# Layer 0's expert scores: one 512-column matmul for two 256-column ones, with the halves joined on VectorE

## The chip, the cores and the metric

The kernel runs on one Trainium2 chip, as one program on 8 cores. Each core works on its own share of the tokens in some stages and on all of the tokens of its group in others; the cores exchange nothing. The time is device microseconds of the slowest core, and lower is better. The matmuls work on float32 numbers that are split in two, a high and a low part in the type float32r, so that each product of matrices is made of three: high by high, high by low and low by high.

## The reference, cut to what matters

Two trunk layers, and in each a product-key expert retrieval (`peer`). Every token picks 16 experts in each of 8 heads. An expert is a row of `u_tab` and a row of `v_tab`.

```python
def one(xt):
    ...
    g = jax.nn.softmax(sc, axis=-1).astype(xt.dtype)
    ue = u_tab[ids]
    ve = v_tab[ids]
    a = jax.nn.gelu(jnp.einsum('thkd,td->thk', ue, xt))
    return jnp.einsum('thk,thkd->td', g * a, ve)
```

In layer 0 every core needs all 256 tokens of its group. It doesn't gather rows there: it computes the score of every token with every one of the 16384 experts, takes the gelu, multiplies by a gate that is zero where the token did not pick the expert, and multiplies the result with all of `v_tab`. The change is in this stage.

## The kernel before, in words

The stage is the function `experts`. It walks over the experts in 128 blocks (`E = NK = 128`) of 128 experts each, and block e goes through these steps. The buffers that are named have two slots, e % 2, unless it says otherwise.

- SyncE loads 128 rows of u (four DMAs of 128 KB) and 128 rows of v (one DMA of 512 KB) into rings of 5 slots. ScalarE's queue issues a DMA of 128 KB for the gates of the block four ahead, into a ring of 8.
- VectorE turns u in blocks of 32 x 32 (`turn_u`, L2362, a STREAM_TRANSPOSE of 1024 elements per partition).
- ScalarE copies the turned u to float32r, which makes `u_hi` (`u_part`, L2324). VectorE subtracts it from u, which makes `u_lo` (`u_rest`, L2367).
- TensorE computes the scores of 128 experts with 256 tokens (`score`): for each of 8 slices k of the 1024 channels, three matmuls of 256 columns through `product` (L230: h_hi by u_hi, L231: h_lo by u_hi, L232: h_hi by u_lo). All 24 add up in one half of a PSUM bank, `ps_act[e % 2]`. The first operand in the code is the stationary one, which is loaded ahead of each matmul.
- ScalarE takes the gelu of the 256 columns from PSUM (L2330). VectorE multiplies it by the gate (L2377, "weigh" below). ScalarE copies the product to `w_hi` (L2339), VectorE makes `w_lo` (L2383).
- ScalarE copies the rows of v to `v_hi` (L2347), VectorE makes `v_lo` (L2386).
- TensorE adds the block to the output (`add`, L230 to L232 with `expert_acc`): 12 matmuls of 512 columns.

The order on each engine is written out by hand, and semaphores bind the engines. TensorE alternates: `score(s + 2)`, then `add(s)`. ScalarE and VectorE each walk through turns; the turn of block e takes the gelu of block e, but works on u of blocks further ahead:

```python
def turn(s):                       # VectorE, e = s + 1
    turn_u(s + 4)
    ...                            # weigh block e, after gelu_done of e
    u_rest(s + 3)
    ...                            # w_lo of e after w_high, v_lo of e after v_high
```

ScalarE's turn is: gelu of e (after `scored`), `u_hi` of e + 2, `w_hi` of e (after `weighed`, and after `summed`, which says that add(e - 2) is done with the slot), the gate DMA, `v_hi` of e. TensorE's score(e) waits for `u_low` of e and for the gelu of e - 2, which frees the PSUM slot; add(e) waits for `w_low` and `v_low` of e. In the last blocks there is no u left to prepare: block 124's turn has the last transpose, block 125's the last `u_rest`.

The operands h_hi and h_lo are the normed tokens in two parts, in two SBUF tensors of 1024 x 3 columns each in layer 0; other stages use them as well.

Of the kernel before, what the change touches and what calls it, by code (L numbers as in the profile page):

```python
# [21 lines left out]
F32R = mybir.dt.float32r  # L22
U32 = mybir.dt.uint32
ALU = mybir.AluOpType
# [143 lines left out]
def sbuf(nc, name, shape, dt=F32):  # L168

    return nc.sbuf_tensor(f"{name}_{nc.next_id()}", shape, dt)  # L170
# [2095 lines left out]
def experts(nc, b, a, l, gates_out, u_in, v_in, g_in):  # L2266
# [7 lines left out]
    with ExitStack() as ctx:  # L2274
# [13 lines left out]
        whi, wlo = sb("w_hi", [P, 2, TOK], F32R), sb("w_lo", [P, 2, TOK], F32R)  # L2288
        acc = ps("expert_acc", [P, SLOT_TILES * 2, 512])
        pa = ps("ps_act", [P, 2, 512])  # L2290
        with stage(nc, "u_turned", "u_high", "u_low", "scored", "gelu_done", "weighed", "w_high",
                   "w_low", "v_high", "v_low", "summed", "last_summed", "gated", "added",
                   also=[*u_in, *v_in, *g_in, *gates_out]) as (
                u_turned, u_high, u_low, scored,
                gelu_done, weighed, w_high, w_low, v_high, v_low, summed, last_summed, gated, added), nc.Block() as block:
            @block.sync
            def _(sp):
# [20 lines left out]
            @block.scalar  # L2318
            def _(act):
                def u_part(e):  # L2320
                    act.wait_ge(u_turned, e + 1)
                    if e >= 2:
                        act.wait_ge(scored, e - 1)
                    act.activation(uhi[:, e % 2, :], u_t[:, e % 2, :], ACT.Copy).then_inc(u_high, 1)  # L2324

                def turn(s):
                    e = s + 1
                    if e < E:
                        act.wait_ge(scored, e + 1)
                        act.activation(act_out[:, e % 2, :], pa[:, e % 2, 0:TOK], ACT.Gelu_apprx_tanh)\  # L2330
                            .then_inc(gelu_done, 1)
                    if s + 3 < E:
                        u_part(s + 3)
                    if e < E:
                        act.wait_ge(weighed, e + 1)
                        if e >= 2:

                            act.wait_ge(summed, e - 1)
                        act.activation(whi[:, e % 2, :], wt[:, e % 2, :], ACT.Copy).then_inc(w_high, 1)  # L2339
                        ahead = e + GATE_RING // 2  # L2340
                        if GATE_RING <= ahead < E:
                            if ahead % 32 == 0:

                                act.wait_ge(gates_out[ahead // 32], GATES_OUT)
                            load_gates(b, act, ahead, g_in)
                        act.wait_ge(v_in[e % ROW_RING], 16 * (e // ROW_RING + 1))
                        act.activation(vhi[:, e % 2, :], v[:, e % ROW_RING, :], ACT.Copy).then_inc(v_high, 1)  # L2347

                u_part(0)
                u_part(1)  # L2350

                act.wait_ge(gates_out[0], GATES_OUT)
                for s in range(-1, E - 1):
                    turn(s)

            @block.vector
            def _(dve):
                def turn_u(e):
                    dve.wait_ge(u_in[e % ROW_RING], 64 * (e // ROW_RING + 1))
                    if e >= 2:  # L2360
                        dve.wait_ge(u_low, e - 1)
                    dve.transpose(u_t[:, e % 2, :].rearrange("p (k m c) -> p m k c", m=4, c=32),  # L2362
                                  u[:, e % ROW_RING, :].rearrange("p (m k c) -> p m k c", m=4, c=32)).then_inc(u_turned, 1)

                def u_rest(e):
                    dve.wait_ge(u_high, e + 1)
                    dve.tensor_tensor(ulo[:, e % 2, :], u_t[:, e % 2, :], uhi[:, e % 2, :].bitcast(F32), ALU.subtract)\  # L2367
                        .then_inc(u_low, 1)

                def turn(s):  # L2370
                    e = s + 1
                    if s + 4 < E:
                        turn_u(s + 4)
                    if e < E:
                        dve.wait_ge(gelu_done, e + 1)
                        dve.wait_ge(g_in[e % GATE_RING], 16 * (e // GATE_RING + 1))
                        dve.tensor_tensor(wt[:, e % 2, :], act_out[:, e % 2, :],  # L2377
                                          g[:, e % GATE_RING].rearrange("p t n -> p (t n)"), ALU.mult).then_inc(weighed, 1)
                    if s + 3 < E:
                        u_rest(s + 3)  # L2380
                    if e < E:
                        dve.wait_ge(w_high, e + 1)
                        dve.tensor_tensor(wlo[:, e % 2, :], wt[:, e % 2, :], whi[:, e % 2, :].bitcast(F32),  # L2383
                                          ALU.subtract).then_inc(w_low, 1)
                        dve.wait_ge(v_high, e + 1)
                        dve.tensor_tensor(vlo[:, e % 2, :], v[:, e % ROW_RING, :], vhi[:, e % 2, :].bitcast(F32),  # L2386
                                          ALU.subtract).then_inc(v_low, 1)

                turn_u(0)
                turn_u(1)  # L2390
                u_rest(0)
                u_rest(1)
                turn_u(2)
                for s in range(-1, E - 1):
                    turn(s)
                for t in range(SLOT_TILES):
                    dve.wait_ge(last_summed, t + 1)
                    dve.tensor_tensor(gx[:, t, :], acc[:, 2 * t:2 * t + 2, :].rearrange("p c n -> p (c n)"),
                                      b.gate[l][:, 1, :], ALU.mult).then_inc(gated, 1)
                for t in range(SLOT_TILES):  # L2400
                    dve.wait_ge(gated, t + 1)
                    dve.tensor_tensor(b.x[:, t, :], b.x[:, t, :], gx[:, t, :], ALU.add).then_inc(added, 1)

            @block.tensor
            def _(pe):
                def score(e):
                    pe.wait_ge(u_low, e + 1)
                    if e >= 2:
                        pe.wait_ge(gelu_done, e - 1)
                    for k in range(KD):  # L2410
                        c = slice(k * P, k * P + P)
                        last = product(pe, pa[:, e % 2, 0:TOK], uhi[:, e % 2, c], ulo[:, e % 2, c],
                                       b.hhi[:, k, 0:TOK], b.hlo[:, k, 0:TOK], k == 0, k == KD - 1)
                    last.then_inc(scored, 1)

                def add(e):
# [185 lines left out]
def program(nc, a):  # L2602
    RETIRED.clear()
    with ExitStack() as ctx:
# [30 lines left out]
        for l in range(DEPTH):  # L2635
            qtiles = queries_of(l)
            NQ = len(qtiles)
            tiles = sorted({0, 1, *qtiles})
            with sbuf(nc, "h_hi", [P, KD, len(tiles) * P], F32R) as b.hhi, \
                    sbuf(nc, "h_lo", [P, KD, len(tiles) * P], F32R) as b.hlo:  # L2640
                with sbuf(nc, "y", [P, max(NQ * NB * BW, rotated_columns(l))]) as b.turn_scratch, \
                        sbuf(nc, "log_gamma", [P, 8]) as b.lg, sbuf(nc, "log_gamma_pairs", [P, 2, H // 2]) as b.lgp:

# [92 lines left out]
```

## Time and profile before

| what | value |
| --- | --- |
| median of 3 runs | 2036.42 us (2035.28 to 2084.12) |
| the profiled execution, its time | 2027.23 us |
| the same execution, span of the slowest core (core 4) | 2025.7 us |
| spans of the 8 cores | 2005.6 to 2025.7 us |
| TensorE busy | 1685.7 us, 83% of the span |
| VectorE busy | 1376.7 us, 68% |
| ScalarE busy | 793.8 us, 39% |

The span runs from the first to the last instruction of a core. Busy times overlap between engines. The average over the span mixes stages with different limits, so what the stage of the change costs is read from windows of it. On the slowest core the stage runs from about 726 us (first score) to about 1453 us (last add). Times in rows are microseconds from the start of the span on core 4, unless marked ns. A row of a timeline gives an instruction's start, its duration, its engine and line, what it writes and reads, and in brackets how long the engine was idle before it and whom it waited for. PE is TensorE, DVE is VectorE, ACT is ScalarE, and a q behind an engine's name is its instruction queue. Many small SBUF tensors of this stage lie in one buffer that was made for the gates, which is why `gates_tile` stands in rows for the turned u, the gelu's output and the weighed product; the line tells which it is.

### The profile page before, as it was taken

How to read it: one execution, taken by the hardware profiler on the slowest of the kernel's cores; microseconds unless marked ns; L12 is line 12 of the kernel's file. 1: busy time of each engine (PE TensorE's matmuls, PEld its weight loads, DVE VectorE, ACT ScalarE, POOL GpSimd, SP SyncE). 2: the span in 40 equal slices, each digit the busy share in tenths (PEclk: the TensorE clock that was granted, in tenths of full speed). 3: DMA queues.
4: the chain of work that ended last, by engine and by line, in shares of the span. 5: the costliest groups of instructions: out<-in, count | busy, mean ns of one | idle time of the engine just before them, and what ended most of it. 6: DMA issues, size and time to landing. Idle time of an engine off the chain costs nothing. (4 is left out here: it accounts for less than half of the span.)

```text
span 2025.7 us, 24778 instructions; the slowest of 8 cores (2005.6 to 2025.7 us)
## 1 busy us (share of the span) xinstructions
PE 1685.7 (83%) x8860; PEld 1366.1 (67%) x8860; DVE 1376.7 (68%) x2323; ACT 793.8 (39%) x1194; POOL 339.8 (17%) x298
## 2 busy tenths in 40 slices
PE   2688777987895869999999999999979668546997
PEld 2566655766854759999999999999767556432332
DVE  5478655784798957777777777777556557594433
ACT  2222453323305745555555555554344356321001
POOL 0270020001606600000000000000031110034553
PEclk7788977897887979999999999999979969777999
DMA  8897324974630699999888888887275149506996
GB/s 264 211 287 226 93 95 146 295 266 82 142 113 1 180 259 250 260 235 232 211 211 210 210 212 211 211 211 190 51 231 180 48 144 304 175 14 197 328 330 238
DMA packets 264411, 392.74 MB, mean 194 GB/s; under 512 B 23937, under 2 KB 173729, under 8 KB 264161
## 3 DMA queue, kind: packets, MB, share of 16 engines
q1 hardware_dynamic: 215249, 319.27, 57.3%
q0 software_dynamic: 16400, 56.16, 8.6%
q10 hardware_dynamic: 32640, 15.74, 4.0%
q8 instruction: 71, 1.16, 0.3%
q14 instruction: 51, 0.42, 0.1%
HBM read 371.43 MB, written 21.71 MB: 194 GB/s over the span
## 5 line engine op out<-in xcount | busy, mean ns | idle before, releaser
L230 PE MATMUL ps_act<-h_hi,u_hi 128*128 128x256 f32 x1024 | 291.0, 284 | 18.6 <-DVE u_lo L2367 18.6
L244 ACT ACTIVATE w_high<-w_raw 128x2048 fp32r<-128x2048 f32 x93 | 177.6, 1913 | 293.5 <-PE proj_acc L232 144.5
L231 PE MATMUL ps_act<-h_lo,u_hi 128*128 128x256 f32 x1024 | 291.3, 284 | 0.0
L232 PE MATMUL ps_act<-h_hi,u_lo 128*128 128x256 f32 x1024 | 291.2, 284 | 0.0
L254 DVE TENSOR_TENSOR w_low<-w_raw,w_high 128x2048 fp32r<-128x2048 f32 x86 | 202.1, 2357 | 73.6 <-PE proj_acc L232 36.9
L254 POOL TENSOR_TENSOR w_low<-w_raw,w_high 128x2048 fp32r<-128x2048 f32 x7 | 33.7, 4814 | 1169.7 <-ACT w_high L244 1169.7
L230 PEld LDWEIGHTS ps_act<-h_hi,u_hi 128*128 128x128 f32 x1024 | 197.7, 193 | 23.9 <-DVE u_lo L2367 19.0
L2386 DVE TENSOR_TENSOR v_lo<-gates_tile,v_hi 128x1024 fp32r<-128x1024 f32 x128 | 156.8, 1225 | 81.4 <-ACT v_hi L2347 81.4
L230 PE MATMUL expert_acc<-v_hi,w_hi 128*128 128x512 f32 x512 | 200.9, 392 | 0.2 <-DVE v_lo L2386 0.2
L231 PEld LDWEIGHTS ps_act<-h_lo,u_hi 128*128 128x128 f32 x1024 | 197.7, 193 | 4.9
L231 PE MATMUL expert_acc<-v_lo,w_hi 128*128 128x512 f32 x512 | 200.7, 392 | 0.0
L232 PE MATMUL expert_acc<-v_hi,w_lo 128*128 128x512 f32 x512 | 199.2, 389 | 0.0
L232 PEld LDWEIGHTS ps_act<-h_hi,u_lo 128*128 128x128 f32 x1024 | 197.7, 193 | 0.0
L230 PE MATMUL proj_acc<-w_high,h_hi 128*128 128x512 f32 x296 | 126.2, 426 | 52.8 <-DVE w_low L254 31.4
L2362 DVE STREAM_TRANSPOSE gates_tile<-gates_tile 128x1024 f32<-128x1024 f32 x128 | 158.3, 1238 | 12.6 <-PEq L2123 12.6
L2367 DVE TENSOR_TENSOR u_lo<-gates_tile,u_hi 128x1024 fp32r<-128x1024 f32 x128 | 156.7, 1225 | 1.3 <-ACT u_hi L2324 1.0
L2324 ACT ACTIVATE u_hi<-gates_tile 128x1024 fp32r<-128x1024 f32 x128 | 134.8, 1053 | 10.6 <-DVE gates_tile L2362 10.5
L2347 ACT ACTIVATE v_hi<-gates_tile 128x1024 fp32r<-128x1024 f32 x128 | 135.5, 1058 | 2.4 <-issue 0.6
L2517 DVE CUSTOM_DVE_ANT_0 products<-u_rows,ps_token 128x1024 f32<-128x1024 f32 x52 | 63.5, 1221 | 101.4 <-DMA u_rows<-peer_u_in,expert_ids 94.9
L2339 ACT ACTIVATE w_hi<-gates_tile 128x256 fp32r<-128x256 f32 x128 | 53.5, 418 | 189.5 <-PE expert_acc L232 187.7
L231 PE MATMUL proj_acc<-w_low,h_hi 128*128 128x512 f32 x296 | 124.0, 419 | 0.0
L232 PE MATMUL proj_acc<-w_high,h_lo 128*128 128x512 f32 x296 | 123.4, 417 | 0.0
(370 smaller groups left out, 3395.7 us busy)
## 6 DMA issues: line engine op xcount, KB each, us to landing
w_raw<-w_in_in SPq DMA_DIRECT2D x64, 1024.0 KB, 9.5
gates_tile<-peer_u_in SPq DMA_DIRECT2D x512, 128.0 KB, 4.4
gates_tile<-peer_v_in SPq DMA_DIRECT2D x128, 512.0 KB, 4.9
late_rows<-w_mod_in SPq DMA_DIRECT2D x32, 512.0 KB
next_rows<-w_mod_in SPq DMA_DIRECT2D x32, 512.0 KB
gates_tile<-gate_scratch ACTq DMA_DIRECT2D x120, 128.0 KB, 4.7
w_raw<-w_branch_in SPq DMA_DIRECT2D x12, 1024.0 KB, 7.0
proj<-w_mod_in SPq DMA_DIRECT2D x16, 512.0 KB, 8.0
```

The lines of the kernel that those rows point to most:

```text
L230: pe.matmul(out, ah, bh, start=first, stop=False, skip_group_check=True)
L231: pe.matmul(out, ah, bl, start=False, stop=False, skip_group_check=True)
L232: return pe.matmul(out, al, bh, start=False, stop=last, skip_group_check=True)
L244: act.activation(b.whi[:, n % b.spl, :], b.wraw[:, raw, :], ACT.Copy).then_inc(high, 1)
L254: dve.tensor_tensor(b.wlo[:, n % b.low_spl, :], b.wraw[:, (n + first) % RAW, :], b.whi[:, n % b.spl, :].bitcast(F32), ALU.subtract).then_i ...
L2324: act.activation(uhi[:, e % 2, :], u_t[:, e % 2, :], ACT.Copy).then_inc(u_high, 1)
L2339: act.activation(whi[:, e % 2, :], wt[:, e % 2, :], ACT.Copy).then_inc(w_high, 1)
L2347: act.activation(vhi[:, e % 2, :], v[:, e % ROW_RING, :], ACT.Copy).then_inc(v_high, 1)
L2362: dve.transpose(u_t[:, e % 2, :].rearrange("p (k m c) -> p m k c", m=4, c=32), u[:, e % ROW_RING, :].rearrange("p (m k c) -> p m k c", m=4 ...
L2367: dve.tensor_tensor(ulo[:, e % 2, :], u_t[:, e % 2, :], uhi[:, e % 2, :].bitcast(F32), ALU.subtract)\
L2386: dve.tensor_tensor(vlo[:, e % 2, :], v[:, e % ROW_RING, :], vhi[:, e % 2, :].bitcast(F32), ALU.subtract).then_inc(v_low, 1)
L2517: dve.tensor_tensor_reduce(prod[:, :], u[:, t % RING, :], xb[:, t % 2].rearrange("p c n -> p (c n)"), 1.0, 0.0, ALU.mult, ALU.add, accum_o ...
```

## The change

The tensors h_hi and h_lo become the two halves of one tensor, `h_hi_lo`. In `score`, the two matmuls that have `u_hi` as the stationary operand become one of 512 columns, with h_hi and h_lo as a moving operand in two runs of 256 columns. Its two results land side by side in a bank of PSUM: columns 0 to 255 take h_hi by u_hi, and columns 256 to 511 take h_lo by u_hi. The matmul h_hi by u_lo adds to columns 0 to 255 as before. So a score is 8 matmuls of 512 columns and 8 of 256, and its result lies in two halves.

ScalarE copies the second half from PSUM to SBUF (`rest_out`), VectorE adds the first half to it (`joined`), and ScalarE's gelu reads the sum from SBUF. The turns are laid out anew around these steps: on VectorE the new addition stands behind the transpose, and `u_rest` moves ahead of weigh. On ScalarE the copy stands where the gelu was, and the gelu follows behind `u_hi`. The PSUM slot is now free after `joined`. The new copy also waits for the weighing of block e - 2, since it writes the buffer that this one reads.

```diff
@@ scalar, turn(s) @@
                     if e < E:
                         act.wait_ge(scored, e + 1)
-                        act.activation(act_out[:, e % 2, :], pa[:, e % 2, 0:TOK], ACT.Gelu_apprx_tanh)\
-                            .then_inc(gelu_done, 1)
+                        if e >= 2:
+                            act.wait_ge(weighed, e - 1)
+                        act.activation(act_out[:, e % 2, :], pa[:, e % 2, TOK:2 * TOK], ACT.Copy).then_inc(rest_out, 1)
                     if s + 3 < E:
                         u_part(s + 3)
                     if e < E:
+                        act.wait_ge(joined, e + 1)
+                        act.activation(act_out[:, e % 2, :], act_out[:, e % 2, :], ACT.Gelu_apprx_tanh)\
+                            .then_inc(gelu_done, 1)
                         act.wait_ge(weighed, e + 1)
@@ vector, turn(s) @@
                     if s + 4 < E:
                         turn_u(s + 4)
                     if e < E:
+                        dve.wait_ge(rest_out, e + 1)
+                        dve.tensor_tensor(act_out[:, e % 2, :], act_out[:, e % 2, :], pa[:, e % 2, 0:TOK], ALU.add)\
+                            .then_inc(joined, 1)
+                    if s + 3 < E:
+                        u_rest(s + 3)
+                    if e < E:
                         dve.wait_ge(gelu_done, e + 1)
                         dve.wait_ge(g_in[e % GATE_RING], 16 * (e // GATE_RING + 1))
                         dve.tensor_tensor(wt[:, e % 2, :], act_out[:, e % 2, :],
                                           g[:, e % GATE_RING].rearrange("p t n -> p (t n)"), ALU.mult).then_inc(weighed, 1)
-                    if s + 3 < E:
-                        u_rest(s + 3)
-                    if e < E:
                         dve.wait_ge(w_high, e + 1)
@@ tensor, score(e) @@
                     if e >= 2:
-                        pe.wait_ge(gelu_done, e - 1)
+                        pe.wait_ge(joined, e - 1)
+                    halves = pa[:, e % 2, :].rearrange("p (i n) -> p i n", i=2)
                     for k in range(KD):
                         c = slice(k * P, k * P + P)
-                        last = product(pe, pa[:, e % 2, 0:TOK], uhi[:, e % 2, c], ulo[:, e % 2, c],
-                                       b.hhi[:, k, 0:TOK], b.hlo[:, k, 0:TOK], k == 0, k == KD - 1)
+                        pe.matmul(halves, uhi[:, e % 2, c], b.both[:, :, k, 0:TOK], start=(k == 0), stop=False,
+                                  skip_group_check=True)
+                        last = pe.matmul(pa[:, e % 2, 0:TOK], ulo[:, e % 2, c], b.hhi[:, k, 0:TOK], start=False,
+                                         stop=(k == KD - 1), skip_group_check=True)
                     last.then_inc(scored, 1)
@@ program @@
-            with sbuf(nc, "h_hi", [P, KD, len(tiles) * P], F32R) as b.hhi, \
-                    sbuf(nc, "h_lo", [P, KD, len(tiles) * P], F32R) as b.hlo:
+            with sbuf(nc, "h_hi_lo", [P, 2, KD, len(tiles) * P], F32R) as b.both:
+                b.hhi, b.hlo = b.both[:, 0], b.both[:, 1]
```

VectorE's queue in the middle of the stage, one turn before: L2362 is the transpose, L2377 weigh, L2367 `u_lo`, L2383 `w_lo`, L2386 `v_lo`.

```order
L2362 STREAM_TRANSPOSE gates_tile_5132<-gates_tile_5132 128x4x8x32
L2377 TENSOR_TENSOR gates_tile_5132<-gates_tile_5132 128x256
L2367 TENSOR_TENSOR u_lo<-gates_tile_5132,u_hi 128x1024
L2383 TENSOR_TENSOR w_lo<-gates_tile_5132,w_hi 128x256
L2386 TENSOR_TENSOR v_lo<-gates_tile_5132,v_hi 128x1024
```

And now, where L2366 is the transpose, L2380 the new addition, L2371 `u_lo`, L2387 weigh, L2390 `w_lo` and L2393 `v_lo`:

```order
L2366 STREAM_TRANSPOSE gates_tile_5131<-gates_tile_5131 128x4x8x32
L2380 TENSOR_TENSOR gates_tile_5131<-gates_tile_5131,ps_act 128x256
L2371 TENSOR_TENSOR u_lo<-gates_tile_5131,u_hi 128x1024
L2387 TENSOR_TENSOR gates_tile_5131<-gates_tile_5131 128x256
L2390 TENSOR_TENSOR w_lo<-gates_tile_5131,w_hi 128x256
L2393 TENSOR_TENSOR v_lo<-gates_tile_5131,v_hi 128x1024
```

Weigh stood second in the turn, and now stands fourth, behind the addition and `u_lo`.

ScalarE's queue in the middle of the stage, one turn before: L2330 is the gelu, L2324 `u_hi`, L2339 `w_hi`, L2248 the gate DMA and L2347 `v_hi`.

```order
L2330 ACTIVATE gates_tile_5132<-ps_act 128x256
L2324 ACTIVATE u_hi<-gates_tile_5132 128x1024
L2339 ACTIVATE w_hi<-gates_tile_5132 128x256
L2248 DMA gates_tile_5132<-gate_scratch 128x2x128
L2347 ACTIVATE v_hi<-gates_tile_5132 128x1024
```

And now, where L2332 is the new copy, L2337 the gelu, L2343 `w_hi` and L2351 `v_hi`:

```order
L2332 ACTIVATE gates_tile_5131<-ps_act 128x256
L2324 ACTIVATE u_hi<-gates_tile_5131 128x1024
L2337 ACTIVATE gates_tile_5131<-gates_tile_5131 128x256
L2343 ACTIVATE w_hi<-gates_tile_5131 128x256
L2248 DMA gates_tile_5131<-gate_scratch 128x2x128
L2351 ACTIVATE v_hi<-gates_tile_5131 128x1024
```

The gelu moved behind `u_hi`; `w_hi`, the DMA and `v_hi` stand in the order that they had. The table load for the gelu, once in the stage, moves with it: it stood ahead of the first L2330, and now stands between the `u_hi` of block 2 and the first gelu, L2337.

## Rows read from the trace of the kernel before

**Rows 1.** The page: busy tenths in 40 slices, TensorE and its granted clock

```profile
PE   2688777987895869999999999999979668546997
...
PEclk7788977897887979999999999999979969777999
```

**Rows 2.** Windows: window, length, busy us (count) by engine, granted clock, DMA share, GB/s

```profile
742.00:1433.00 691.00, 691.00 (x4428) 630.62 (x4427) 530.16 (x616) 345.44 (x492) 0.00 (x0) 1.00 0.90 217
```

**Rows 3.** Waits, 760 to 1430 us: who waited for whom, us in total, times, longest

```profile
ACT w_hi L2339 <- PE expert_acc L232: 175.5, 119, 1.7
ACT gates_tile L2330 <- PE ps_act L232: 156.4, 119, 1.3
DVE w_lo L2383 <- ACT w_hi L2339: 78.8, 119, 0.9
DVE v_lo L2386 <- ACT v_hi L2347: 77.8, 119, 0.9
```

**Rows 4.** Timeline, TensorE: first matmul of a score, of an add, of the next score

```profile
1003.29 0.28 PE L230 MATMUL ps_act<-h_hi,u_hi 128*128 128x256 f32 x1
...
1006.16 0.40 PE L230 MATMUL expert_acc<-v_hi,w_hi 128*128 128x512 f32 x1
...
1008.91 0.28 PE L230 MATMUL ps_act<-h_hi,u_hi 128*128 128x256 f32 x1
```

**Rows 5.** Timeline, VectorE at the stage's start, six instructions without a wait

```profile
740.10 0.38 DVE L2377 TENSOR_TENSOR gates_tile<-gates_tile 128x256 f32<-128x256 f32 x1
740.41 1.22 DVE L2367 TENSOR_TENSOR u_lo<-gates_tile,u_hi 128x1024 fp32r<-128x1024 f32 x1
741.54 0.42 DVE L2383 TENSOR_TENSOR w_lo<-gates_tile,w_hi 128x256 fp32r<-128x256 f32 x1
741.92 1.23 DVE L2386 TENSOR_TENSOR v_lo<-gates_tile,v_hi 128x1024 fp32r<-128x1024 f32 x1
743.06 1.24 DVE L2362 STREAM_TRANSPOSE gates_tile<-gates_tile 128x1024 f32<-128x1024 f32 x1
744.22 0.38 DVE L2377 TENSOR_TENSOR gates_tile<-gates_tile 128x256 f32<-128x256 f32 x1
```

**Rows 6.** Timelines, ScalarE and VectorE: weigh to w_hi to v_hi to v_lo

```profile
740.52 0.42 ACT L2339 ACTIVATE w_hi<-gates_tile 128x256 fp32r<-128x256 f32 x1 [1.75 <-DVE gates_tile L2377]
740.84 1.05 ACT L2347 ACTIVATE v_hi<-gates_tile 128x1024 fp32r<-128x1024 f32 x1
...
1014.79 0.42 ACT L2339 ACTIVATE w_hi<-gates_tile 128x256 fp32r<-128x256 f32 x1 [1.47 <-PE expert_acc L232]
1014.81 0.37 ACTq L2248 DMA_DIRECT2D gates_tile<-gate_scratch  x1
1015.22 1.06 ACT L2347 ACTIVATE v_hi<-gates_tile 128x1024 fp32r<-128x1024 f32 x1
...
1016.31 1.22 DVE L2386 TENSOR_TENSOR v_lo<-gates_tile,v_hi 128x1024 fp32r<-128x1024 f32 x1 [0.64 <-ACT v_hi L2347]
```

**Rows 7.** The tile gates_tile: two VectorE lines, durations ns min/median/max

```profile
L2386 DVE TENSOR_TENSOR v_lo<-gates_tile,v_hi x128: 1218/1225/1227, 737.8 to 1448.9; 128x1024 fp32r<-128x1024 f32 x128
...
L2398 DVE TENSOR_TENSOR gates_tile<-expert_acc,gates x2: 1224/1224/1225, 1452.0 to 1453.3; 128x1024 f32<-128x1024 f32 x2
```

**Rows 8.** Timelines, the stage's start: block 0's gelu and weigh

```profile
731.31 1.28 ACT L2330 ACT_TABLE_LOAD   x1 [5.40 <-PE ps_act L232]
...
735.25 1.05 ACT L2324 ACTIVATE u_hi<-gates_tile 128x1024 fp32r<-128x1024 f32 x1
...
735.38 0.42 DVE L2377 TENSOR_TENSOR gates_tile<-gates_tile 128x256 f32<-128x256 f32 x1 [5.93 <-ACT gates_tile L2330]
```

**Rows 9.** Timelines: v_lo of blocks 3 and 123, and the last add's first and last matmul

```profile
752.05 1.23 DVE L2386 TENSOR_TENSOR v_lo<-gates_tile,v_hi 128x1024 fp32r<-128x1024 f32 x1 [0.52 <-ACT v_hi L2347]
...
1426.57 1.23 DVE L2386 TENSOR_TENSOR v_lo<-gates_tile,v_hi 128x1024 fp32r<-128x1024 f32 x1 [0.65 <-ACT v_hi L2347]
...
1450.30 0.47 PE L230 MATMUL expert_acc<-v_hi,w_hi 128*128 128x512 f32 x1 [0.15 <-DVE v_lo L2386]
...
1452.90 0.39 PE L232 MATMUL expert_acc<-v_hi,w_lo 128*128 128x512 f32 x1
```

**Rows 10.** Timeline, TensorE in layer 0's projection, at a lower granted clock

```profile
124.22 0.63 PE L232 MATMUL proj_acc<-w_high,h_lo 128*128 128x512 f32 x1
124.64 0.63 PE L230 MATMUL proj_acc<-w_high,h_hi 128*128 128x512 f32 x1
```

More of the change, by code:

```diff
@@ L2290, in experts @@
         pa = ps("ps_act", [P, 2, 512])
-        with stage(nc, "u_turned", "u_high", "u_low", "scored", "gelu_done", "weighed", "w_high",
+        with stage(nc, "rest_out", "joined", "u_turned", "u_high", "u_low", "scored", "gelu_done", "weighed", "w_high",
                    "w_low", "v_high", "v_low", "summed", "last_summed", "gated", "added",
                    also=[*u_in, *v_in, *g_in, *gates_out]) as (
-                u_turned, u_high, u_low, scored,
+                rest_out, joined, u_turned, u_high, u_low, scored,
                 gelu_done, weighed, w_high, w_low, v_high, v_low, summed, last_summed, gated, added), nc.Block() as block:
```

## The prediction

> **What bounds the kernel now.** I read the page's slices first: TensorE is busy in nine tenths and more through the middle of the span, at full granted clock, and that middle is the stage of the change [rows 1]. The windows say the same sharply: in 691 us TensorE is busy 691, VectorE 530 and ScalarE 345, and the granted clock is 1.00, the 2.4 GHz level [rows 2]. The reader is to see that TensorE never pauses, and that VectorE, with 77% busy, looks far from the bound. The waits come next. In 119 turns, all long ones are of ScalarE and VectorE. ScalarE waits for TensorE twice a turn, 1.3 us for the score and 1.5 us for `summed`, and VectorE waits 0.7 us for `w_hi` and 0.7 us for `v_hi` [rows 3]. TensorE waits for nobody.
>
> The timeline gives the price of a matmul. A score of 24 matmuls takes 1006.16 - 1003.29 = 2.87 us, 0.120 us each. An add of 12 takes 1008.91 - 1006.16 = 2.75 us, 0.229 us each [rows 4]. So a turn is 5.62 us, and v_lo confirms it: from block 3 to block 123, (1426.57 - 752.05) / 120 = 5.62 [rows 9].
>
> **TensorE's part.** A score streams as many columns as before: 24 x 256 = 6144, and 8 x 512 + 8 x 256 = 6144. Only eight matmuls and their weight loads go. Two of 256 columns take 0.239 us, one of 512 takes 0.229, so a score saves 8 x 0.010 = 0.08 us, and TensorE alone could turn in 5.54 us. With 126 scores at full clock that is 10 us. The trace has no matmul whose moving operand is two runs far apart. One bound is the 0.229 us of a contiguous one [rows 4]. The other is 0.42 us, what 512 columns take at half rate (124.64 - 124.22 [rows 10]). I take 0.229, since at 1.00 clock it is the nearest row; the price of more is in the rivals.
>
> The Trainium skill, "TensorE: Matmul & The Clock Gate", section "Back-to-back issue gap", puts a fixed 2.5 ns on each matmul besides its columns; by it a score would save 0.02 us, not 0.08, and TensorE's period would be 5.60 us. The rows disagree with it: 0.120 against 107 ns of columns is 13 ns. The forecast doesn't hang on either.
>
> **VectorE and ScalarE: the chain of a turn.** VectorE gets one addition of 256 elements a turn. ScalarE gets one copy. By busy time both fit: about 0.31 and 0.28 us more in a turn of 5.6. What counts is the order. VectorE's v_lo needs v_hi, ScalarE issues v_hi behind w_hi, w_hi needs weigh, and weigh stands in VectorE's queue. So there is a loop, v_lo to the next v_lo, that involves TensorE nowhere. In starts:
>
> - v_lo to transpose 743.06 - 741.92 = 1.14, transpose to the next 744.22 - 743.06 = 1.16 [rows 5];
> - weigh to w_hi 740.52 - 740.10 = 0.42 [rows 5, 6], w_hi to v_hi with the gate DMA between 1015.22 - 1014.79 = 0.43, v_hi to v_lo 1016.31 - 1015.22 = 1.09 [rows 6].
>
> Before, that is all: 1.14 + 1.16 + 0.42 + 0.43 + 1.09 = 4.24 us. It fits in 5.62, which is why VectorE idles twice. Now two instructions stand ahead of weigh, the addition (0.31, as 740.41 - 740.10) and u_lo (1.13, as 741.54 - 740.41) [rows 5]. The loop becomes 4.24 + 0.31 + 1.13 = 5.68 us, more than TensorE's new 5.54 and a little more than the old 5.62. VectorE's two idle stretches don't help: w_lo already fits beside v_hi, and the wait for w_hi is now made by weigh itself.
>
> Is anything later in this loop? The gelu waits for the addition, and takes about 0.4 us plus 0.03 at each end. That lies beside u_lo's 1.13. u_hi must be there before u_lo. ScalarE starts its copy behind v_hi, so u_hi ends some 2.3 us after v_hi started, and u_lo starts 1.09 + 1.14 + 1.16 + 0.31 = 3.7 us after. Behind the gelu stand w_hi, the gate DMA and v_hi, all in the sum. The copy's extra wait (weighing of e - 2) is over a turn earlier. The gate DMA is issued in the same place as before, and lands a block or more early. SyncE's loads wait for transposes and v_low, which come more slowly than now, so they ask for no more than the 217 GB/s that they get [rows 2].
>
> The addition reads PSUM. Lower bound: VectorE takes 1224 ns with a PSUM operand and 1225 without [rows 7], so nothing. Upper bound: 0.42 us instead of 0.38, as for weigh right after a wait [rows 5, 8], plus as much for the semaphores that each of the moved instructions waits for, 0.1 us together. On the other side the loop can be 0.04 shorter by the rounding of its seven terms. I take 5.68 and keep 5.64 to 5.80.
>
> **The sum, on the profiled execution.**
>
> 1. Start. The gelu's table load took 1.28 us in ScalarE's wait for the gates, at 731.31. Now it stands behind u_hi of block 2, which ended at 735.25 + 1.05 = 736.30 [rows 8]. So load to 737.58, gelu to 738.0, weigh 738.03, w_hi 738.45, v_hi 738.77 (0.32 without the DMA [rows 6]), v_lo of block 0 at 739.86. Blocks 1 to 3 have no gate DMA, 5.57 each: v_lo of block 3 at 756.6, where it was 752.05. Plus 4.5.
> 2. Middle. 120 turns of 5.68 are 681.6 us, against 674.5: plus 7.1. TensorE at first runs ahead at 5.54. Its add of block 3 would start at about 758.5, 0.7 us after v_low of block 3, so its slack is used up within some ten blocks.
> 3. End. Before, TensorE had 26.7 us to do after v_lo of block 123 started (1426.57 to 1452.90 + 0.39 [rows 9]). Now it is right behind VectorE, whose last turns are short: 5.57, then 4.41 without the transpose, then twice 1.13 + 0.41 + 0.41 + 0.42 + 0.32 + 1.09 = 3.78 without u. Sum 17.5, plus v_lo's 1.2 and the last add's 3.0 (1450.30 to 1453.29): 21.8. Minus 4.9.
>
> Together 4.5 + 7.1 - 4.9 = plus 7 us: 2027.2 becomes 2034. That execution lay 9 us below the median of the runs shown, so for the median I add the 7 to 2036.4: **2043 us**.
>
> The Trainium skill, "ScalarE: Activation LUTs", section "What ACT_TABLE_LOAD costs", counts a drain of 1.38 us besides the load's 1.28. The load's duration agrees with the row; a drain in the open would make the sum plus 8.
>
> Other stages: h_hi and h_lo lie where they lay, the size is the same, and no other instruction changes. Two more semaphores are cleared. I count nothing.
>
> **The rivals.**
>
> *A, TensorE stays the bound.* If the loop closes in under 5.54 us, 0.14 less than my sum, the whole 10 us come out: 2036.4 - 10 = 2026 us. For it: VectorE would be busy only (530 / 691) x 5.62 + 0.31 = 4.6 us a turn. Against it: all seven links of the loop are measured starts, none with a wait in it that could shrink.
>
> *B, slower by over 2%: the moving operand in two runs streams slower.* Place: the eight 512-column matmuls of a score. If each costs x more than 0.229, TensorE's period is 5.54 + 8x. It decides from x = 0.02 us, where it passes the loop's 5.68; at 0.05 the kernel is 2% slower. At half rate x is 0.19, the period 7.1, and 126 turns give 126 x 1.5 = 186 us: 2222 us. For it: no row shows such an operand. Against: each run is 256 contiguous columns, and the output is 512 contiguous ones. The Trainium skill, "PSUM — Partial Sum Buffer", section "Specifications (TRN2)", warns that non-contiguous access slows matmuls significantly; no row before shows one.
>
> *C, the loop is longer than my bounds.* A link grows by 0.1 to 0.2 us where PSUM is read while TensorE fills the other bank, or where a wait on two semaphores costs. At 5.90 it is 120 x 0.28 = 34 us over the old pace, and with start and end 2070 us, still within 2%.
>
> **How the numbers follow.** The forecast (loop 5.64 to 5.80) gets 0.70, giving 2038 to 2057. A gets 0.16, B 0.04, C 0.08, and something I don't see 0.02. The range takes in A and the forecast, 2025 to 2058; C's and B's 12% lie mostly outside. 2% of this kernel is 41 us, about what a measurement tells from no change. Forecast, A and nearly all of C lie within. Faster by more needs four times TensorE's saving: 0.01. Slower by more is B and the edge of C: 0.05.
>
> **What would show it.** Right: a turn of 5.68 us on VectorE with no idle except ahead of v_lo (for v_hi) and ahead of w_lo (for w_hi). TensorE idle 0.1 to 0.2 us a turn ahead of each add, waiting for v_lo, from about block 10. ScalarE no longer waiting for `expert_acc`. Score matmuls 0.229 and 0.120 us apart, the first v_lo near 739.9, and an end about 7 us later. Wrong: TensorE busy without a gap at 5.54 us a turn would be A. 512-column score matmuls over 0.25 us apart would be B. A new wait inside the loop (u_lo for u_hi, weigh for the gelu) would be C, and each of them would move the time with the turn's length, 1.2 us for every 0.01.

## The result, and the profile after

The changed kernel takes 2043.7 us in the median of 11 runs, the kernel before 2031.6 us in the median of its 11 runs of the same comparison. The ratio is 1.0066, with a 95% interval of 1.0047 to 1.0084: 13 us slower, between 10 and 17. That is clear of noise, and well within 2%. In some executions the cores of one die run at a lower granted clock and the time is longer; the ratios, here and below, leave those out. The forecast of 2043 us stood on the first three runs of the kernel before, whose median was 5 us higher than that of all 11, so the size to compare with is the difference: 7 forecast, 13 measured. That 2043 met 2043.7 so closely is luck: a base that was too high made up for a step that was too small.

The profiled execution is now that of core 5, with a span of 2042.2 us. The stage starts at another time on each core and in each execution: ScalarE's first read of the scores came at 726 to 739 us before and at 731 to 751 us in the changed kernel, since it waits for the gates to be written, and in the other experiments below it spread just as far. So spans differ by more than the change is worth, and I compare the stage by itself: from ScalarE's first instruction on `ps_act` to the start of the last matmul into `expert_acc`, as the tile views of all 8 cores give them.

```
                         stage, us, over 8 cores
before                   717.9 to 719.2
after                    727.9 to 730.6
```

The stage is 9 to 13 us longer on every core, 10 us in the mean. It is as busy for TensorE as it was: in a window of 700 us (columns as in [rows 2]) the row says 699.80, while VectorE rose from 77% to 80%.

```profile
757.00:1457.00 700.00, 699.80 (x3441) 577.60 (x3440) 562.46 (x738) 381.78 (x614) 0.00 (x0) 1.00 0.84 214
```

The waits of the changed kernel from 800 to 1400 us, to be held against [rows 3]:

```profile
ACT gates_tile L2337 <- DVE gates_tile L2380: 161.0, 105, 1.5
ACT w_hi L2343 <- DVE gates_tile L2387: 111.2, 106, 1.1
DVE v_lo L2393 <- ACT v_hi L2351: 67.0, 105, 0.7
DVE w_lo L2390 <- ACT w_hi L2343: 51.5, 106, 0.5
PEld expert_acc L230 <- issue: 18.9, 93, 0.3
```

Before, ScalarE waited for TensorE twice a turn. Now no row of ScalarE or VectorE names TensorE: the two wait for each other alone. And TensorE's weight load has a gap ahead of an add, 0.2 us in 93 turns, that it did not have.

One turn of VectorE in the changed kernel, with the start of the next:

```profile
1003.63 0.38 DVE L2380 TENSOR_TENSOR gates_tile<-gates_tile,ps_act 128x256 f32<-128x256 f32 x1
1003.93 1.21 DVE L2371 TENSOR_TENSOR u_lo<-gates_tile,u_hi 128x1024 fp32r<-128x1024 f32 x1
1005.06 0.42 DVE L2387 TENSOR_TENSOR gates_tile<-gates_tile 128x256 f32<-128x256 f32 x1
1005.97 0.43 DVE L2390 TENSOR_TENSOR w_lo<-gates_tile,w_hi 128x256 fp32r<-128x256 f32 x1 [0.49 <-ACT w_hi L2343]
1007.03 1.23 DVE L2393 TENSOR_TENSOR v_lo<-gates_tile,v_hi 128x1024 fp32r<-128x1024 f32 x1 [0.63 <-ACT v_hi L2351]
1008.17 1.24 DVE L2366 STREAM_TRANSPOSE gates_tile<-gates_tile 128x1024 f32<-128x1024 f32 x1
1009.33 0.38 DVE L2380 TENSOR_TENSOR gates_tile<-gates_tile,ps_act 128x256 f32<-128x256 f32 x1
```

And ScalarE's side of the same turn:

```profile
1005.51 0.42 ACT L2343 ACTIVATE w_hi<-gates_tile 128x256 fp32r<-128x256 f32 x1 [1.05 <-DVE gates_tile L2387]
1005.52 0.37 ACTq L2248 DMA_DIRECT2D gates_tile<-gate_scratch  x1
1005.93 1.06 ACT L2351 ACTIVATE v_hi<-gates_tile 128x1024 fp32r<-128x1024 f32 x1
1006.90 0.36 ACT L2332 ACTIVATE gates_tile<-ps_act 128x256 f32<-128x256 f32 x1
```

The reader can walk the loop through both: addition to u_lo 0.30, u_lo to weigh 1.13, weigh to w_hi 0.45, w_hi to v_hi 0.42, v_hi to v_lo 1.10, v_lo to transpose 1.14, transpose to the next addition 1.16. That is 5.70 us, and each start in it is released by the step before it. The turn was 5.62 [rows 4].

TensorE at the end of the same score and the beginning of the add:

```profile
1005.52 0.39 PE L2420 MATMUL ps_act<-h_hi_lo,u_hi 128*128 128x512 f32 x1
...
1007.98 0.40 PE L2420 MATMUL ps_act<-h_hi_lo,u_hi 128*128 128x512 f32 x1
1008.21 0.28 PE L2422 MATMUL ps_act<-h_hi_lo,u_lo 128*128 128x256 f32 x1
1008.40 0.47 PE L230 MATMUL expert_acc<-v_hi,w_hi 128*128 128x512 f32 x1
1008.71 0.40 PE L231 MATMUL expert_acc<-v_lo,w_hi 128*128 128x512 f32 x1
...
1011.22 0.39 PE L2420 MATMUL ps_act<-h_hi_lo,u_hi 128*128 128x512 f32 x1
```

v_lo started at 1007.03, took 1.23 and ended at 1008.26; the add starts 0.14 later. A matmul of 256 columns is otherwise followed after 0.12 us, and here after 0.19. The add's second matmul starts 0.31 behind its first, where it is 0.24 in a kernel in which TensorE doesn't wait (e3_matmul_alone below). So TensorE stands still for 0.14 us a turn, in these two places. In e3_matmul_alone, without a pause, its turn is 5.59, which is 0.11 less than 5.70. The busy rows don't show it, since a matmul's recorded duration reaches far into the next: the pitch does.

The stage's anchors, those that the sum went by [rows 8, 9]: the first copy, the table load, v_lo of blocks 0 and 3, the first matmul of block 3's add, v_lo of block 123, the last matmul.

```profile
751.29 0.38 ACT L2332 ACTIVATE gates_tile<-ps_act 128x256 f32<-128x256 f32 x1 [10.30 <-DMA gate_scratch<-gates_tile_first]
751.57 1.05 ACT L2324 ACTIVATE u_hi<-gates_tile 128x1024 fp32r<-128x1024 f32 x1
752.64 1.28 ACT L2337 ACT_TABLE_LOAD   x1
...
756.24 1.23 DVE L2393 TENSOR_TENSOR v_lo<-gates_tile,v_hi 128x1024 fp32r<-128x1024 f32 x1 [0.52 <-ACT v_hi L2351]
...
773.01 1.22 DVE L2393 TENSOR_TENSOR v_lo<-gates_tile,v_hi 128x1024 fp32r<-128x1024 f32 x1 [0.52 <-ACT v_hi L2351]
...
776.30 0.40 PE L230 MATMUL expert_acc<-v_hi,w_hi 128*128 128x512 f32 x1
...
1457.66 1.23 DVE L2393 TENSOR_TENSOR v_lo<-gates_tile,v_hi 128x1024 fp32r<-128x1024 f32 x1 [0.63 <-ACT v_hi L2351]
...
1479.51 0.39 PE L232 MATMUL expert_acc<-v_hi,w_lo 128*128 128x512 f32 x1
```

### The profile page after: what moved, and what is told of

It reads as the page before. It is cut to its first block and busy times, and to the rows that moved or that the text cites. A ratio compares the mean times of both kernels' runs of the same rounds, so it can differ in the third digit from the quotient of the medians.

```text
span 2042.2 us, 23114 instructions; the slowest of 8 cores (2015.5 to 2042.2 us)
## 1 busy us (share of the span) xinstructions
PE 1694.6 (83%) x7836; PEld 1307.6 (64%) x7836; DVE 1411.4 (69%) x2451; ACT 834.0 (41%) x1322; POOL 341.6 (17%) x298
## 5 line engine op out<-in xcount | busy, mean ns | idle before, releaser
L2420 PE MATMUL ps_act<-h_hi_lo,u_hi 128*128 128x512 f32 x1024 | 370.0, 401 | 30.0 <-DVE u_lo L2371 30.0
L2422 PE MATMUL ps_act<-h_hi_lo,u_lo 128*128 128x256 f32 x1024 | 289.0, 282 | 0.0
L2420 PEld LDWEIGHTS ps_act<-h_hi_lo,u_hi 128*128 128x128 f32 x1024 | 194.6, 190 | 77.2 <-DVE u_lo L2371 30.5
L2393 DVE TENSOR_TENSOR v_lo<-gates_tile,v_hi 128x1024 fp32r<-128x1024 f32 x128 | 156.8, 1225 | 81.1 <-ACT v_hi L2351 81.1
L230 PE MATMUL expert_acc<-v_hi,w_hi 128*128 128x512 f32 x512 | 209.2, 409 | 1.1 <-DVE v_lo L2393 1.1
L2422 PEld LDWEIGHTS ps_act<-h_hi_lo,u_lo 128*128 128x128 f32 x1024 | 195.4, 191 | 4.9
L2366 DVE STREAM_TRANSPOSE gates_tile<-gates_tile 128x1024 f32<-128x1024 f32 x128 | 158.3, 1238 | 23.0 <-PEq L2123 23.0
L230 PE MATMUL proj_acc<-w_high,h_hi_lo 128*128 128x512 f32 x296 | 124.3, 420 | 54.4 <-DVE w_low L254 35.0
L2371 DVE TENSOR_TENSOR u_lo<-gates_tile,u_hi 128x1024 fp32r<-128x1024 f32 x128 | 154.6, 1208 | 0.5 <-ACT u_hi L2324 0.5
L2324 ACT ACTIVATE u_hi<-gates_tile 128x1024 fp32r<-128x1024 f32 x128 | 134.8, 1053 | 20.9 <-DVE gates_tile L2366 20.8
L2351 ACT ACTIVATE v_hi<-gates_tile 128x1024 fp32r<-128x1024 f32 x128 | 135.8, 1061 | 0.6 <-issue 0.3
L2337 ACT ACTIVATE gates_tile<-gates_tile 128x256 f32<-128x256 f32 x128 | 53.6, 419 | 193.2 <-DVE gates_tile L2380 193.2
L231 PE MATMUL proj_acc<-w_low,h_hi_lo 128*128 128x512 f32 x296 | 122.5, 414 | 0.0
L232 PE MATMUL proj_acc<-w_high,h_hi_lo 128*128 128x512 f32 x296 | 122.0, 412 | 0.0
L230 PEld LDWEIGHTS expert_acc<-v_hi,w_hi 128*128 128x128 f32 x512 | 96.1, 188 | 39.9 <-issue 22.9
L2571 PE MATMUL expert_acc<-v_rows,weight_window 128*64 128x512 f32 x208 | 101.9, 614 | 10.6 <-DVE weight_window L2519 10.5
```

What stands on the lines that cost most here:

```text
L230: pe.matmul(out, ah, bh, start=first, stop=False, skip_group_check=True)
L231: pe.matmul(out, ah, bl, start=False, stop=False, skip_group_check=True)
L232: return pe.matmul(out, al, bh, start=False, stop=last, skip_group_check=True)
L2420: pe.matmul(halves, uhi[:, e % 2, c], b.both[:, :, k, 0:TOK], start=(k == 0), stop=False, skip_group_check=True)
L2422: last = pe.matmul(pa[:, e % 2, 0:TOK], ulo[:, e % 2, c], b.hhi[:, k, 0:TOK], start=False, stop=(k == KD - 1), skip_group_check=True)
```

## The experiments

All are compared with the kernel before, and ahead of each result stands what was expected of the run before it was made. Ratios have their 95% intervals; the stage is as above, and resolves about 1 us, where a ratio over the whole kernel resolves about 5.

```
run                            ratio (interval)            stage, us
e1_weigh_first                 1.0013 (0.9986 to 1.0041)   716.7 to 717.7
e2_old_matmuls                 1.0061 (1.0041 to 1.0081)   727.9 to 728.7
e3_matmul_alone                0.9995 (0.9967 to 1.0024)   714.4 to 715.8
e4_order_alone                 0.9994 (0.9968 to 1.0020)   716.7 to 719.0
e5_extra_op                    1.0265 (1.0221 to 1.0309)   769.7 to 770.5
e6_extra_op_weigh_first        1.0007 (0.9985 to 1.0030)   716.7 to 718.9
e7_gate_dma_early              1.0019 (0.9992 to 1.0046)   714.3 to 717.0
e8_all_three                   0.9998 (0.9977 to 1.0019)   715.2 to 716.3
e9_one_run                     one execution               716.8 to 717.9
e10_old_matmuls_weigh_first    one execution               719.8 to 720.9
```

**Weigh ahead of u_lo.** The changed kernel, with one step of VectorE's turn moved back:

```diff
                             .then_inc(joined, 1)
-                    if s + 3 < E:
-                        u_rest(s + 3)
-                    if e < E:
                         dve.wait_ge(gelu_done, e + 1)
                         dve.wait_ge(g_in[e % GATE_RING], 16 * (e // GATE_RING + 1))
                         dve.tensor_tensor(wt[:, e % 2, :], act_out[:, e % 2, :],
                                           g[:, e % GATE_RING].rearrange("p t n -> p (t n)"), ALU.mult).then_inc(weighed, 1)
+                    if s + 3 < E:
+                        u_rest(s + 3)
+                    if e < E:
                         dve.wait_ge(w_high, e + 1)
```

> Theory (the loop v_lo, transpose, addition, u_lo, weigh, w_hi, v_hi sets the turn): with weigh moved back ahead of u_lo, u_lo's 1.13 us leave the loop and the gelu's wait enters it, 1.14 + 1.16 + 0.41 + 0.45 + 0.42 + 0.43 + 1.09 = 5.10 us, so TensorE is the bound again at 2.81 + 2.75 = 5.56 us a turn. Time about 7 us below the kernel before, ratio 0.996, turn 5.56 us, TensorE without gaps. Rival (it is the added work itself, the copy and the addition, wherever it stands): turn stays near 5.70, ratio near 1.006.

The stage fell from 728 to 717 us: the loss is gone, with all the added work still in. ScalarE waits for TensorE again, as the waits of this kernel's core 4 from 800 to 1400 us say:

```profile
ACT gates_tile L2332 <- PE ps_act L2423: 133.7, 107, 1.3
ACT w_hi L2343 <- PE expert_acc L232: 98.9, 107, 1.2
...
DVE gates_tile L2385 <- ACT gates_tile L2337: 51.8, 107, 0.5
```

The last row is weigh, which now waits 0.48 us a turn for the gelu.

The gain over the kernel before is 1 to 2 us where I expected 7, and in the whole kernel's ratio nothing. Two terms were too good, as the next runs show: the matmuls', and the start.

**The old matmuls in the new structure.**

```diff
-                        pe.matmul(halves, uhi[:, e % 2, c], b.both[:, :, k, 0:TOK], start=(k == 0), stop=False,
+                        pe.matmul(pa[:, e % 2, 0:TOK], uhi[:, e % 2, c], b.hhi[:, k, 0:TOK], start=(k == 0), stop=False,
+                                  skip_group_check=True)
+                        pe.matmul(pa[:, e % 2, TOK:2 * TOK], uhi[:, e % 2, c], b.hlo[:, k, 0:TOK], start=False, stop=False,
                                   skip_group_check=True)
```

> The changed kernel with its copy, addition and order, but with 24 matmuls of 256 columns again. Theory (the loop is the bound): TensorE would need 5.62 us a turn, still less than the loop's 5.70, so turn 5.70 and ratio 1.005 to 1.007, no different from the change. Rival (the matmul with its operand in two runs is what costs): the time falls back to the kernel before, ratio 1.000, turn 5.62.

The same stage as the change, 728 us. With the loop in place, the merged matmul gains nothing and costs nothing that shows in the stage.

**The merged matmul alone.** The kernel before, with only `score` changed; the gelu reads columns 0 to 255, so the product of h_lo and u_hi is left out of the scores.

```diff
-                        last = product(pe, pa[:, e % 2, 0:TOK], uhi[:, e % 2, c], ulo[:, e % 2, c],
-                                       b.hhi[:, k, 0:TOK], b.hlo[:, k, 0:TOK], k == 0, k == KD - 1)
+                        pe.matmul(halves, uhi[:, e % 2, c], b.both[:, :, k, 0:TOK], start=(k == 0), stop=False,
+                                  skip_group_check=True)
+                        last = pe.matmul(pa[:, e % 2, 0:TOK], ulo[:, e % 2, c], b.hhi[:, k, 0:TOK], start=False,
+                                         stop=(k == KD - 1), skip_group_check=True)
```

> The kernel before with only the matmuls merged; the gelu reads the first half as before, so h_lo by u_hi is left out of the scores. Theory: TensorE alone, turn 2.81 + 2.75 = 5.56 us against 5.62, 126 x 0.06 = 8 us less, ratio 0.996. Rival (the merged matmul brings nothing on the clock because the weight load sets the pitch, or costs): ratio 1.000 or more.

The stage is 3.5 us shorter, not 8. TensorE's timeline in this kernel, the first matmuls of a score, an add and the next score:

```profile
1003.19 0.39 PE L2413 MATMUL ps_act<-h_hi_lo,u_hi 128*128 128x512 f32 x1
...
1006.00 0.40 PE L230 MATMUL expert_acc<-v_hi,w_hi 128*128 128x512 f32 x1
1006.24 0.40 PE L231 MATMUL expert_acc<-v_lo,w_hi 128*128 128x512 f32 x1
...
1008.78 0.39 PE L2413 MATMUL ps_act<-h_hi_lo,u_hi 128*128 128x512 f32 x1
```

The score takes 2.81 us, 0.06 less than before, but the add takes 2.78, 0.03 more than before [rows 4], though nothing in it was changed. A turn is 5.59 us: 0.03 saved, 126 times, is the 3.5 us, within the rounding of the rows.

**The order alone.** The kernel before, with u_lo ahead of weigh.

```diff
                     if s + 4 < E:
                         turn_u(s + 4)
+                    if s + 3 < E:
+                        u_rest(s + 3)
                     if e < E:
                         dve.wait_ge(gelu_done, e + 1)
...
                                           g[:, e % GATE_RING].rearrange("p t n -> p (t n)"), ALU.mult).then_inc(weighed, 1)
-                    if s + 3 < E:
-                        u_rest(s + 3)
-                    if e < E:
                         dve.wait_ge(w_high, e + 1)
```

> The kernel before with only VectorE's order changed, u_lo ahead of weigh. Theory: the loop grows from 4.24 to 4.24 + 1.13 = 5.37 us, which fits in TensorE's 5.62, so turn 5.62 and ratio 1.000 (0.999 to 1.001). Rival (the order alone costs the time): ratio 1.004 or more, turn 5.70.

No difference, in the ratio and in the stage. A loop of 5.37 us fits in 5.62. Neither the order nor the addition alone costs anything; together they pass the bound.

**One more addition, in either order.** Behind the new addition stands another of 256 elements:

```diff
                             .then_inc(joined, 1)
+                        dve.tensor_tensor(spare[:, :], b.x[:, 0, 0:TOK], b.x[:, 0, 0:TOK], ALU.add)
```

> The changed kernel with one more VectorE addition of 256 elements behind the new one, into a tensor that nobody reads. Theory (weigh is in the loop that sets the turn, so all that stands ahead of it is paid in full): turn 5.70 + 0.31 = 6.01 us, 120 x 0.31 = 37 us more than the change, ratio near 1.025. Rival (VectorE has idle time in each turn that takes it up): ratio as the change, 1.006.

> The same extra addition, in the order of e1_weigh_first, where it stands in VectorE's wait for the gelu (0.48 us idle). Theory: hidden, turn 5.59 us and stage 717 us as in e1_weigh_first, ratio 1.000 to 1.002. Rival (VectorE's amount of work is what counts): 37 us more than e1_weigh_first, ratio 1.018.

In the order of the change it costs 42 us of stage, which is 0.33 in each of some 126 turns; 37 was expected, from a pitch of 0.31. In the other order it costs nothing, 717 us as without it. This is the sharpest of the pairs: the same instruction on the same engine, in another place. VectorE's timeline of the first shows the 0.33 from it to u_lo:

```profile
1004.44 0.38 DVE L2381 TENSOR_TENSOR gates_tile<-gates_tile,ps_act 128x256 f32<-128x256 f32 x1
1004.75 0.41 DVE L2383 TENSOR_TENSOR spare<-x 128x256 f32<-128x256 f32 x1
1005.08 1.22 DVE L2372 TENSOR_TENSOR u_lo<-gates_tile,u_hi 128x1024 fp32r<-128x1024 f32 x1
```

And that of the second shows it in the wait for the gelu, which shrinks from 0.48 to 0.15:

```profile
1004.23 0.41 DVE L2383 TENSOR_TENSOR spare<-x 128x256 f32<-128x256 f32 x1
1004.79 0.42 DVE L2387 TENSOR_TENSOR gates_tile<-gates_tile 128x256 f32<-128x256 f32 x1 [0.15 <-ACT gates_tile L2338]
```

**The gate DMA out of the loop.** The changed kernel, in which ScalarE issues it earlier:

```diff
                         act.activation(act_out[:, e % 2, :], act_out[:, e % 2, :], ACT.Gelu_apprx_tanh)\
                             .then_inc(gelu_done, 1)
+                        ahead = e + GATE_RING // 2
+                        if GATE_RING <= ahead < E:
+                            if ahead % 32 == 0:
+                                act.wait_ge(gates_out[ahead // 32], GATES_OUT)
+                            load_gates(b, act, ahead, g_in)
...
                         act.activation(whi[:, e % 2, :], wt[:, e % 2, :], ACT.Copy).then_inc(w_high, 1)
-                        ahead = e + GATE_RING // 2
-                        if GATE_RING <= ahead < E:
-                            if ahead % 32 == 0:
-                                act.wait_ge(gates_out[ahead // 32], GATES_OUT)
-                            load_gates(b, act, ahead, g_in)
```

> The changed kernel with the gate DMA issued behind the gelu, in ScalarE's wait for weigh, instead of between w_hi and v_hi. Theory: the link w_hi to v_hi falls from 0.43 to 0.32 us, the loop from 5.70 to 5.59, which is TensorE's own turn as the trace of e3_matmul_alone has it (5.59); stage some 11 to 13 us shorter than in the change (728 to about 716), ratio 1.000 to 1.002. Rival (the issue of a DMA costs ScalarE nothing on this path): ratio 1.006.

The stage fell to 715 us, 13 less than the change. ScalarE's timeline shows v_hi 0.32 us behind w_hi where it was 0.42, and 5.60 us from one w_hi to the next:

```profile
1000.84 0.42 ACT L2349 ACTIVATE w_hi<-gates_tile 128x256 fp32r<-128x256 f32 x1 [1.05 <-DVE gates_tile L2387]
...
1006.44 0.42 ACT L2349 ACTIVATE w_hi<-gates_tile 128x256 fp32r<-128x256 f32 x1 [1.05 <-DVE gates_tile L2387]
1006.76 1.04 ACT L2351 ACTIVATE v_hi<-gates_tile 128x1024 fp32r<-128x1024 f32 x1
```

And its waits from 800 to 1400 us name VectorE alone, these two:

```profile
ACT gates_tile L2337 <- DVE gates_tile L2380: 164.4, 107, 1.5
ACT w_hi L2349 <- DVE gates_tile L2387: 112.2, 107, 1.1
```

A tenth of a microsecond on another link of the loop undoes the whole loss, though VectorE's order and the added work stay as they are. The loop and TensorE now run level, at 5.59 us a turn: no wait of ScalarE names TensorE, and TensorE's starts are those of e3_matmul_alone, without a pause ahead of an add.

**All three repairs.** Weigh ahead of u_lo, the gate DMA early, and a first small gelu that brings the table load forward:

```diff
+                act.activation(warm[:, :], b.ident[:, 0:8], ACT.Gelu_apprx_tanh)
                 u_part(0)
                 u_part(1)
```

> The changed kernel with weigh ahead of u_lo, the gate DMA behind the gelu, and the table load taken early by a gelu of 8 elements at the head of ScalarE's stage. Theory: TensorE is the bound at 5.59 us, and the start is 1.3 us earlier than in e1_weigh_first (first v_lo 3.6 us after the first copy instead of 4.9), stage 715 to 716 us against 718 to 719 before: ratio 0.998 to 1.000, the best that this change can give. Rival (TensorE's saving is lost to something else): stage 717 or more.

The stage is 716 us, 2 to 3 less than before, and the ratio is 1: no version here is measurably faster than the kernel before, over the whole kernel. That e1_weigh_first and e6_extra_op_weigh_first stay at 717 where the early DMA alone reaches 715 lies in the start. Weigh of block 0 now stands ahead of u_lo of block 2, for which TensorE waits. The first matmul of block 2's score comes 4.7 us after ScalarE's first read of the scores in e1_weigh_first, 3.3 us in e8_all_three and 2.6 us in e7_gate_dma_early and e3_matmul_alone, by their timelines of core 4.

**Why the matmuls gave 0.03 and not 0.08.** e9_one_run takes a contiguous operand of 512 columns. They are other columns than the score needs, so it leaves out both products with u_hi and computes others in their place; only its times count. e10_old_matmuls_weigh_first has 24 matmuls of 256 again. Both have the order in which TensorE is the bound.

```diff
-                        pe.matmul(halves, uhi[:, e % 2, c], b.both[:, :, k, 0:TOK], start=(k == 0), stop=False,
-                                  skip_group_check=True)
+                        pe.matmul(pa[:, e % 2, :], uhi[:, e % 2, c],
+                                  b.both.rearrange("p i k n -> p (i k n)")[:, 384 * k:384 * k + 512],
+                                  start=(k == 0), stop=False, skip_group_check=True)
```

> The order of e1_weigh_first, with a moving operand of 512 columns that lie in one run; it takes the wrong columns, so h_hi and h_lo by u_hi are replaced by other products. Here TensorE is the bound, so the price of a matmul shows. Theory A (two runs far apart cost some ns at each of the eight matmuls, which is why a score takes 2.81 us and not 2.79): pitch 0.229 instead of 0.233 to 0.238, score 2.79 us, stage 2 to 3 us shorter than e1_weigh_first. Theory B (the runs don't matter, the alternation of 512 and 256 columns does): score 2.81 us, stage 717 us.

> The order of e1_weigh_first with 24 matmuls of 256 columns. Theory (with the loop out of the way, the merge is worth what e3_matmul_alone showed, 0.03 us a turn): turn 5.62 us against 5.59, stage 720 to 721 us against 717. Rival (the merge is worth the 0.08 us of the prediction): stage 727.

The contiguous operand changed nothing: stage 717 us, score 2.81, add 2.78. So the two runs are free. With 24 matmuls the stage is 720 us, score 2.87 and add 2.75. So wherever TensorE runs without a pause, an add takes 2.78 us behind a score of merged matmuls (six kernels: e1, e3, e6, e7, e8 and e9) and 2.75 behind one of 24 (before, e4 and e10). It doesn't hang on VectorE's or ScalarE's order, since that differs among the six. Nor is the merged score ahead of the add enough for it. In the changed kernel, where TensorE pauses ahead of the add, the add's last 11 starts and the next score's first span 1011.22 - 1008.71 = 2.51 us, as they do in the kernel before (2.75 less 0.24), where e3_matmul_alone takes 1008.78 - 1006.24 = 2.54. The cause stays open.

## Why the prediction was right, and where it was off

The forecast was plus 7 us, 2043 us, by a loop of VectorE and ScalarE that passes TensorE's turn. The mechanism is shown by experiment, from five sides: the loss goes when u_lo leaves the loop, it goes when the gate DMA does, it stays when the matmuls are put back, it grows by an addition's pitch a turn when one is put in, and it is absent with the order alone. The steps, one by one:

- **The loop.** 5.68 us predicted, 5.70 measured. The difference is in one link: weigh to w_hi is 0.45, not 0.42, since weigh takes 0.42 us behind u_lo where it took 0.38 behind the transpose [rows 5]. The bounds for the addition's PSUM operand weren't needed: its duration is 0.38 and its pitch 0.30. Over 120 turns the middle is (1457.66 - 773.01) - (1426.57 - 752.05) = plus 10.1 us where the sum had 7.1.
- **The start.** Plus 4.5 predicted. From ScalarE's first read of the scores to v_lo of block 3, the changed kernel takes 773.01 - 751.29 = 21.7 us and the kernel before 752.05 less 734.97, when its first gelu began, 17.1: plus 4.6. The table load came where the order put it, 1.28 us long, and the gelu started 0.01 us behind it (752.64 + 1.28 to 753.93 by the timeline). So the 1.38 us of drain that the Trainium skill ("ScalarE: Activation LUTs", "What ACT_TABLE_LOAD costs") adds to a load did not stand in the open behind this one. Ahead of it, u_hi ended at 752.62, and the load followed 0.02 us later.
- **The end.** Minus 4.9 predicted, and (1479.90 - 1457.66) - 26.72 = minus 4.5 measured.
- **The sum.** 4.6 + 10.1 - 4.5 = plus 10 us in the stage, where 7 was forecast: the loop's length, 0.025 us a turn too short, makes up the 3. The ratio says 13, between 10 and 17, so 10 is at its lower end. For what lies outside the stage the prediction counted nothing, and that isn't settled. All eight kernels here that have `h_hi_lo` and a ratio, the change among them, come out 2 to 7 us above what their stages say, and e4_order_alone, which keeps the two tensors, does not. Seven of the eight gaps lie within their intervals, that of e7_gate_dma_early just outside, and no run isolates a cause.
- **TensorE's saving was the step that missed.** The prediction took 0.08 us a turn, from 0.120 and 0.229 us a matmul. e3_matmul_alone gives 0.03: the score gained 0.06, and half of that went in the add behind it. It didn't touch the forecast, as the loop decided, but rival A would have come out at 3 to 4 us of gain and not 10. The Trainium skill ("TensorE: Matmul & The Clock Gate", "Back-to-back issue gap") gives its 2.5 ns as the gap of an isolated matmul, and by it a turn would have gained 0.02. That is near the 0.03, but it is no proof of the rule: the pitch of 512 columns is 0.23 us here, 16 ns over the 213 of the columns.
- **TensorE's slack.** Forecast as 0.7 us at block 3, used up within some ten blocks. That holds for four of the cores, and not for the slowest. On cores 1, 3, 4 and 6 a score ahead of an add takes 2.82 us or less until 57 us after the first copy, and 2.87 us or more at 60: the tenth block. On cores 0, 2, 5 and 7 that comes after 102 to 117 us, near the twentieth. There TensorE has more in hand: on core 5 block 3's add starts at 776.30, which is 2.1 us after v_lo of block 3 ended (773.01 + 1.22), and the loop takes back 0.11 us a turn.
- **The rivals.** A (TensorE stays the bound) fell, by little: e7_gate_dma_early takes 0.11 us out of the loop, and with that the loop is no longer than TensorE's turn. B (the operand in two runs) fell in e2_old_matmuls and e9_one_run. The sentence of the Trainium skill that the prediction set beside B ("PSUM — Partial Sum Buffer", "Specifications (TRN2)") stands in a row on PSUM; both kernels write PSUM contiguously, so no run here tests it there. C (a longer loop than 5.80) did not occur.

## What to carry to other kernels

A busy share of 77% says nothing on whether an engine can take one more instruction. Ask which instructions of two engines wait for each other in a ring, add up their starts once around, and compare with the bound's turn: here 4.24 us under 5.62, then 5.70 over 5.59. A step that several others wait for goes ahead of a step that has a whole turn to spare, and DMA issues go where their queue waits anyway. Before merging matmuls to save issues, read the pitch of both shapes: 0.01 us each was at stake, and the join that it needed cost more.

## What the runs showed of the hardware that I had not expected

Where TensorE didn't pause, adds of 12 unchanged matmuls took 2.78 us behind a score of 8 merged matmuls and 8 single ones, and 2.75 behind one of 24, at a granted clock of 1.00 in both, in nine kernels; the cause is open. A moving operand in two runs of 256 columns, 12 KB apart, streamed as fast as one run of 512: score 2.81 us in both. Where ScalarE issues a DMA between two ACTIVATEs, the second starts 0.42 to 0.43 us after the first, and 0.32 without it: the issue costs ScalarE's stream 0.1 us. And a VectorE operation of 256 elements takes 0.38 us behind a transpose and 0.42 behind a subtraction or a wait.
